# A late norm's mean moved into the fourth tile, and a skewed third tile at the opening, in a float32 transformer stack

## The edit

The mean is multiplied within the fourth tile, ahead of its fifth chunk. VectorE does the first four additions of squares, then the splits of weights that belong to the first tile, then the last three additions. At the opening alone, TensorE multiplies 26 idle products (128 columns each) ahead of everything else; the third of the tiles that run together goes three chunks behind the first two; and the splits of the first four tiles' weights stand ahead of chunks 0, 1, 3 and 6 of x instead of 0, 1, 2 and 3.

```diff
-            def dve(self, dve):
+            def dve(self, dve, first, last):
                 for i, (c, other) in enumerate(self.PAIRS):
+                    if not first <= i < last:
+                        continue
...
+            SPLIT_AT = {0: 0, 1: 1, 3: 2, 6: 3}
...
-                        if c < 4:
-                            self.run.split_high(act, c)
+                        if c in self.SPLIT_AT:
+                            self.run.split_high(act, self.SPLIT_AT[c])
...
-                    self.squares.dve(dve)
                 else:
                     for c in range(DC):
-                        if c < 4:
-                            self.run.split_low(dve, c)
+                        if c in self.SPLIT_AT:
+                            self.run.split_low(dve, self.SPLIT_AT[c])
                         self.low(dve, c)
-                    self.squares.dve(dve)
                     for u in range(4, self.run.ring):
                         self.run.split_low(dve, u)
...
             def tensor(self, pe):
+                if self.opening:
+                    pe.wait_ge(filled.sem, filled.at(3))
+                    idle(pe, 26, 3)
                 for head, segments in self.parts:
                     head.pe(pe)
                     for i, seg in enumerate(segments):
                         first = seg.tiles[0:seg.together]
                         if i == 0 and head.begins:
                             head.begin(pe, seg)
+                        behind = 3 if self.opening else 0
                         for k in range(0 if i == 0 and head.begins else seg.kc):
                             if i == 0:
                                 head.wait_lo(pe, k)
                             elif seg.ready is not None:
                                 pe.wait_ge(g_lo.sem, g_lo.at(seg.ready + k + 1))
-                            for tile in first:
+                            for tile in first[0:2]:
+                                self.pe_chunk(pe, tile, k)
+                            for tile in first[2:]:
+                                if k >= behind:
+                                    self.pe_chunk(pe, tile, k - behind)
+                        for k in range(seg.kc - behind, seg.kc):
+                            for tile in first[2:]:
                                 self.pe_chunk(pe, tile, k)
                         for t, tile in enumerate(seg.tiles[seg.together:]):
-                            if t == 1 and i == 0 and head.late:
-                                if self.opening:
-                                    pe.wait_ge(filled.sem, filled.at(5))
-                                head.squares.mean(pe)
                             if seg.prep:
                                 seg.prep.pe(pe, self, tile)
                             for k in range(seg.kc):
+                                if t == 0 and k == 4 and i == 0 and head.late:
+                                    if self.opening:
+                                        pe.wait_ge(filled.sem, filled.at(5))
+                                    head.squares.mean(pe)
                                 self.pe_chunk(pe, tile, k)
...
                         if i == 0 and head.late:
+                            head.squares.dve(dve, 0, 4)
                             for u in tiles[0].splits:
                                 self.split_low(dve, u)
+                            head.squares.dve(dve, 4, 7)
                             head.late.wait(dve)
```

## The computation

```python
def rmsnorm(x, g):
    y = xf * lax.rsqrt(jnp.mean(xf * xf, axis=-1, keepdims=True) + EPS)
    return (y * g.astype(jnp.float32)).astype(x.dtype)

def first_block(x, ...):
    for l in range(DEPTH):                       # DEPTH = 2
        h = rmsnorm(x, g_pre_mix[l])
        y = token_mixer(h, w_in[l], ...)         # z = h @ w_in, ...
        x = x + rmsnorm(y, g_post_mix[l])
        h = rmsnorm(x, g_pre_ffn[l])
        y = conv_ffn(h, w_up[l], ffn_conv_w[l], w_down[l])
        x = x + rmsnorm(y, g_post_ffn[l])
    return x
```

## The kernel as it stood

| what | value |
|---|---|
| median of 3 runs | 2978.61 us (2978.24 to 2980.07) |
| profiled execution: time, span | 2980.32 us, 2978.2 us |
| TensorE busy | 2872.0 us, 96% of the span |
| VectorE busy, ScalarE busy | 1767.1 us, 1173.4 us |
| granted TensorE clock | 0.992 |
| idle time of TensorE before line 1007, ended by line 641 / line 852 | 12.8 us / 12.0 us |
| 24 idle products in one row, from 262.46 us | 5.52 us |

### Its profile

One profiled execution on the slowest core, in us unless ns is written; L12 is line 12 of the kernel. 1 busy time (PEld: TensorE's weight loads), 2 busy tenths in 40 slices (PEclk: granted clock), 3 DMA queues, 4 the chain that ended last, 5 costly groups with the idle time before them and its releaser, 6 DMA issues. The chain is left out here.

```text
span 2978.2 us, 36028 instructions
## 1 busy us (share of the span) xinstructions
PE 2872.0 (96%) x14692; PEld 2420.9 (81%) x14692; DVE 1767.1 (59%) x2624; ACT 1173.4 (39%) x1729; POOL 152.3 (5%) x174
## 2 busy tenths in 40 slices
PE   8999999999899999999988999999999999999999
PEld 6657888878477888889955999999999975688887
DVE  6667866668567667665566565435534128565563
ACT  5255524343445424342155343213323236543342
POOL 0101000000110000100020100000000003100001
PEclk9999999999999999999999999999999999999999
DMA  5303343333122343425621112122122221222322
GB/s 201 106 15 106 95 139 99 101 119 120 36 78 72 98 142 94 140 92 183 206 71 36 57 57 64 56 72 64 60 59 62 69 92 30 99 92 85 106 89 82
DMA packets 84181, 271.52 MB, mean 91 GB/s; under 512 B 9264, under 2 KB 12208, under 8 KB 83632
## 3 DMA queue, kind: packets, MB, share of 16 engines
q1 hardware_dynamic: 84016, 269.21, 28.4%
HBM read 267.08 MB, written 2.10 MB: 90 GB/s over the span
## 5 line engine op out<-in xcount | busy, mean ns | idle before, releaser
L1007 PE MATMUL PS<-HH,WH 128*128 128x512 f32 (+1 forms) x3032 | 998.4, 366 | 35.4 <-DVE HL L641 12.8
L1007 PE MATMUL PS<-HL,WH 128*128 128x512 f32 (+1 forms) x3032 | 993.1, 364 | 0.0
L1007 PE MATMUL PS<-HH,WL 128*128 128x512 f32 (+1 forms) x3032 | 993.0, 364 | 0.0
L852 DVE TENSOR_TENSOR WL<-STAGE,WH 128x1024 fp32r<-128x1024 f32 (+2 forms) x420 | 482.1, 1150 | 517.1 <-ACT WH L846 516.8
L846 ACT ACTIVATE WH<-STAGE 128x1024 fp32r<-128x1024 f32 (+2 forms) x420 | 407.2, 972 | 634.2 <-DMA STAGE<-in_w_down 273.7
L1007 PEld LDWEIGHTS PS<-HH,WH 128*128 128x128 f32 x3032 | 559.6, 188 | 108.7 <-issue 15.0
L1007 PEld LDWEIGHTS PS<-HL,WH 128*128 128x128 f32 x3032 | 560.2, 188 | 65.2 <-issue 1.7
L1007 PEld LDWEIGHTS PS<-HH,WL 128*128 128x128 f32 x3032 | 560.1, 188 | 64.3
L1007 PE MATMUL PS<-GH,WL 128*128 128x512 f32 (+1 forms) x880 | 294.7, 367 | 0.0
L1007 PE MATMUL PS<-GH,WH 128*128 128x512 f32 (+1 forms) x880 | 294.7, 367 | 0.0
L1007 PE MATMUL PS<-GL,WH 128*128 128x512 f32 (+1 forms) x880 | 294.6, 367 | 0.0
(11 more groups left out here) (240 smaller groups left out, 2587.6 us busy)
## 6 DMA issues: line engine op xcount, KB each, us to landing
STAGE<-in_w_up SPq DMA_DIRECT2D x176, 512.0 KB, 3.5
MODBUF<-in_w_mod SPq DMA_DIRECT2D x96, 512.0 KB, 4.3
STAGE<-in_w_in SPq DMA_DIRECT2D x84, 512.0 KB, 3.6
STAGE<-in_w_down SPq DMA_DIRECT2D x64, 384.0 KB, 3.1
STAGE<-in_w_down SPq DMA_DIRECT2D x64, 320.0 KB, 2.9
STAGE<-in_w_out SPq DMA_DIRECT2D x32, 512.0 KB, 4.6
BM<-in_na_bias SPq DMA_DIRECT2D x24, 256.0 KB, 3.0
CR<-in_const_ret SPq DMA_DIRECT2D x2, 1664.0 KB, 8.6
```

What stands on the lines that cost most here:

```text
L852: dve.tensor_tensor(WL[unit.slot][:, 0:size], STAGE[unit.slot][:, 0:size], WH[unit.slot][:, 0:size].bitcast(F32), ALU.subtract).then_inc(w ...
L1007: ins = pe.matmul(self.acc(tile, col, tn), w[:, c:c + P], r[:, k, t0:t0 + tn], start=(k == 0 and m == 0), stop=(k == seg.kc - 1 and m == 2))
```

## A guess before measuring

TensorE was taken to bound the kernel, with gains only where it waits: 5.3 us at block 1's feed-forward norm and 2.4 us at the opening, sum 7.7 us, taken as 7.4; predicted 2971.2 us, range 2969.0 to 2974.2.

## Measured

Change in run time: -0.35%.

The changed kernel takes 2967.21 us (median of 8 runs, 2966.42 to 2971.92), the kernel before 2978.43 us (median of 8, 2975.43 to 2980.07): ratio 0.9965, 95% interval 0.9954 to 0.9976. That is 11.2 us by the medians and 10.4 us by the ratio. The profiled execution took 2967.18 us with a span of 2965.1 us and a mean granted clock of 0.994.

A forecast was written before the change was run, and what follows sets the result against it.

The forecast's parts named there:

- Faster by over 0.2%: Whole kernel: a time under 2972.65 us, given a chance of 0.72.
- The opening: Start of the kernel: six chunks done by the third tile's weights instead of two, 18 chunks ending at 26.5 us, 2.4 us earlier.
- The mean four chunks earlier: Block 1's feed-forward norm: 0.90 us wait gone, about 0.1 us restart, 2.7 us from four chunks; fifth tile about 3.8 us earlier.
- The clock kept through a shorter wait: Block 1's feed-forward norm: seven matmuls behind the fifth tile's wait keep pace if it shrinks to about 2.3 us; another 1.5 us.
- The idle products: At the opening: they end near 8.6 us, about when the first halves are ready, so they cost nothing.
- The two other norms: The two norms with a ring of 6: they have no such wait, so nothing was counted.

## Afterwards

### Why the prediction was right in direction and too small

The forecast was 2971.2 us (7.4 us faster) with a range of 2969.0 to 2974.2 us; the median was 2967.21 us, 11.2 us faster by the medians (ratio 0.9965, interval 0.9954 to 0.9976, which is 7 to 14 us). "Faster by over 0.2%" was right, and the time lies below the range.

**The steps that failed, in short.** The opening was put at 2.4 us, reckoned from a single trace of the old one; the opening's part alone made the kernel 4.8 us faster by the medians, and in three traces of the old order and three of the new one the fourth tile starts 3.2 us apart on average. The granted clock in the rest of the kernel was put at nothing without a reason; where no instruction moved, the traces of the two kernels differ by about 4 us. A third step missed the other way: 1.5 us for a clock that stays up through a shorter wait, which came to 0. Why the clock differed there stays open.

**Main cause.** TensorE bounds this kernel, and two of the places where it lost time were shortened. At block 1's feed-forward norm the fourth tile no longer waits 0.9 us, and the fifth tile waits 2.28 us instead of 5.02 us; the same 40 matmuls took 17.6 us in both traces of the kernel before and 13.6 and 13.7 us in both of the changed kernel: 4.0 us. With this part alone (the mean within the fourth tile, and VectorE's additions on both sides of the weights' split) the kernel took 2974.64 us against 2978.82 us. At the opening the fourth tile started at 28.9 and 30.0 us before and at 26.9 and 26.6 us after: 2.7 us. With this part alone (the idle products, the third tile three chunks behind, the later weight splits) the kernel took 2974.06 us, again against 2978.82 us. The two parts alone add up to 8.9 us by the medians, within the interval of the whole.

**The mean four chunks earlier: right.** The prediction let the mean and the fifth tile start 3.8 us earlier, because the chain behind the mean (logarithm, exponential, the weights' split) would stay 6.04 us long. Its own terms (0.9, 0.1 and 2.7 us) add up to 3.7 us. The chain stayed 6.04 us to the digit, and the gain there was 4.0 us in the traces. The seven additions of VectorE were no hindrance: the last three ended at 908.55 us, and the mean began at 910.41 us.

**The clock kept through a shorter wait: this step failed.** The prediction added 1.5 us, since behind a wait of 5.02 us seven matmuls had run at half pace and behind one of 1.91 us, at the opening, they had not. Behind the 2.28 us wait eight ran at half pace, with a granted clock of 0.50 from 916.6 to 920.0 us (1.2 GHz of 2.4), in all four traces that have this wait. The term was worth 0, so this norm's gain of 5.3 us came out at 4.0 us. The one good case it leaned on was misread, and luck besides. Ahead of that 1.91 us wait TensorE was itself at half pace, its matmuls 0.43 us apart:

```profile
10.31 0.63 PE L1007 MATMUL PS<-HL,WH 128*128 128x512 f32 x1
10.74 0.63 PE L1007 MATMUL PS<-HH,WL 128*128 128x512 f32 x1
```

So there was no full clock to keep: there the clock rose between 10.74 us and the restart at 13.28 us. And in a second profile the kernel before restarted at 13.29 us, behind 1.51 us of idle time, and stayed at half pace until 16.86 us.

**The opening, 2.4 us: the order was right, the starting point was not.** Six chunks (of three matmuls each) are done ahead of the last restart instead of two, and TensorE runs on without a wait behind it: restart 14.56 us instead of the estimated 14.2 us, fourth tile at 26.9 us instead of 26.5 us. Against the trace that the prediction read this is 2.0 us. But that trace showed the fastest of three old openings: 28.9, 30.0 and 31.2 us, the last from a kernel with the mean's part alone. It goes with how many of the first matmuls run at half pace, 6, 14 and 20 in these three, and the new opening has none of them: 26.9, 27.1 and 26.6 us. So the term is 1.8 to 4.6 us by the traces, 3.2 us between the two means, and the medians of the opening's part alone gave 4.8 us (2.4 to 7.7 us by the interval of the ratio). This is the step of the sum that was sized too small. The Trainium skill, page "TensorE: Matmul & The Clock Gate", section "What's actually happening", says that the point at which the clock rises varies between runs of one kernel, since the chip's watching does not restart with the kernel. The traces agree that it varies: of its first matmuls the kernel before had 6 at half pace in one trace and 14 in the other.

**The idle products: needed together with the skewed tile, not alone.** The prediction only said that they cost nothing. In the changed kernel they hold the first product of halves back by 0.8 us (8.89 us, where its operand was ready at 8.05 us), but the next tile's product waits for its weights until 10.49 us in any case, so that held. What they bring is the clock. The whole change without them took 2971.04 us against the 2967.21 us with them, with 13 matmuls at half pace and the fourth tile at 28.4 us; measured against the kernel before, the two ratios have intervals that overlap (0.9968 to 0.9986, and 0.9954 to 0.9976), so the 1.5 us at the fourth tile is the firmer figure. The kernel before with nothing but them took 2977.28 us (ratio 0.9995, 0.9986 to 1.0004): the wait of 2.20 us for the third tile's weights came behind them, and the clock was 0.50 right after it. With the skewed tile the waits there are 0.67 and 0.37 us, and the clock stays.

**What was not in the sum: the clock elsewhere.** The same 20 matmuls near 145 us took 10.6 and 9.2 us before and 7.7 us after in both traces; in the first trace of each the granted clock there was 0.55 and 1.00; with 0.8 us near 640 us, 1.9 us from 1479 to 1629 us and a loss of 1.0 us behind that, this makes about 4 us of the 9.7 us between the mean of the two traces of each kernel (some 0.9 us are lost again in small pieces elsewhere). No instruction moved there. That the change causes it is not shown: with the mean's part alone the stretch near 145 us was at full clock, and with the whole change less the idle products at half. Whether the change brings it about or a few traces fell that way stays open, and with it about two fifths of the gain in the traces.

The mean granted clocks of all the runs say that the total of halved time is not what sets the two kernels apart. It was 0.9926 on average over the 33 runs of the kernel before and 0.9934 over the 8 of the changed kernel; among the 33, 0.001 more clock goes with about 1.3 us less time, so as an estimate the difference is worth 1 us. At the same mean clock of 0.994, six runs of the kernel before took 2977.7 us on average and four of the changed kernel 2967.0 us. A mean does not tell where the halved stretches fall, and it leaves out the slow start. With 4.0 us at the norm and 2.7 to 3.2 us at the opening placed by traces, 3 to 4 us of the 10.6 us stay unplaced.

**The two other norms** that multiply from the unscaled x (their weights come through a ring of 6 slots) were to gain nothing, and no gain but that of the clock near 640 us shows there: around the first of them, from 153 to 637 us, the same matmuls took 483.9 or 484.0 us in all four traces, and behind the second, from 644 to 912 us, 267.6 to 267.8 us.

### What to carry to other kernels

A mean or reduction that opens a long chain of other engines belongs inside the tile ahead of the one that needs the chain: each chunk moved behind it is taken off the wait, one for one, as long as a wait is left. Price a shortened TensorE wait by its length alone unless it nearly vanishes; here 2.3 us cost as many slow matmuls as 5 us (eight against seven), and 0.9 us none. Do not read a cold start from one trace: profile the kernel before twice, since in a second trace and in a kernel with the same opening it ended 1.1 and 2.3 us later than in the lucky first one.

### What the hardware showed beyond the expected

- A wait of 2.28 us behind gapless matmuls was followed by eight matmuls at a granted clock of 0.50, in each of the four traces that have it; a wait of 0.90 us was not. The length alone does not decide it. A wait of 1.90 us behind idle products, near 640 us, is in all eight traces; half pace followed in three of them, as in the first trace of before (first fence), and full pace in five, as in the changed kernel (second fence). A wait of 2.05 to 2.36 us, also behind idle products, near 2549 us, was followed by full pace (0.23 us apart) in all eight.

```profile
639.39 0.62 PE L1007 MATMUL PS<-HH,WH 128*128 128x512 f32 x1 [1.90 <-DVE HL L641]
639.80 0.63 PE L1007 MATMUL PS<-HL,WH 128*128 128x512 f32 x1
```

```profile
634.48 0.50 PE L1010 MATMUL PS<-HH,WH 128*128 128x512 f32 x1 [1.90 <-DVE HL L646]
634.81 0.39 PE L1010 MATMUL PS<-HL,WH 128*128 128x512 f32 x1
```

- The granted clock's column reads 1.00 in the opening even where matmuls begin 0.43 us apart: the stretch from 13.2 to 19.3 us with the mean's part alone, where 14 matmuls were done in 6.1 us. At the start of an execution the distance from start to start tells the clock, not the column:

```profile
13.20:19.30 6.10, 6.08 (x14) 4.79 (x15) 3.27 (x4) 3.79 (x6) 0.00 (x0) 1.00 0.56 224
```

- Stretches of 3.4 to 10.2 us at a granted clock of 0.50 come and go between executions of the same kernel: 50.7 and 37.1 us of them in all in the two traces of the kernel before. The 33 runs of the kernel before took from 2974.66 us at a mean granted clock of 0.995 to 2985.25 us at 0.990.
